# Branch gates and merge gates as one stage of seven-product units

**Trace summary.** How to read it: one execution, slowest core, us unless ns; L and a number is a source line. 1 busy time by engine, 2 the same in 40 slices (tenths; PEclk the granted TensorE clock), 3 DMA queues, 4 the chain that set the end, 5 groups by cost and what they waited for, 6 DMA issues and landing times. The chain is left out here.

```text
span 4045.0 us, 48831 instructions
## 1 busy us (share of the span) xinstructions
PE 3812.3 (94%) x18971; PEld 1966.4 (49%) x18971; DVE 2105.6 (52%) x3541; ACT 1295.2 (32%) x2539; POOL 725.0 (18%) x660
## 2 busy tenths in 40 slices
PE   6999899999799989999999989898999999999998
PEld 3444354444577764444444434343554355555443
DVE  7688426653566655222216867523455543443378
ACT  3333123464455547201110001111231355555400
POOL 0000010000666640022213332213110000000032
PEclk7999999999999999999999999999999999999999
DMA  5122673567654544222324633321111100000133
GB/s 188 48 50 47 112 158 103 117 118 126 180 175 159 168 142 145 79 68 83 135 83 146 227 111 129 110 83 63 47 37 34 33 1 8 8 1 6 52 130 109
DMA packets 590152, 386.33 MB, mean 96 GB/s; under 512 B 412019, under 2 KB 525783, under 8 KB 586979
## 3 DMA queue, kind: packets, MB, share of 16 engines
q1 hardware_dynamic: 573059, 315.57, 28.3%
q0 software_dynamic: 10336, 42.47, 2.9%
q10 hardware_dynamic: 6528, 25.17, 1.6%
HBM read 252.59 MB, written 130.55 MB: 95 GB/s over the span
## 5 line engine op out<-in xcount | busy, mean ns | idle before, releaser
L632 PE MATMUL bank<-uT,front_W 128*128 128x512 f32 (+1 forms) x1216 | 489.4, 564 | 4.8 <-ACT front_b_ L839 4.8
L564 PE MATMUL bank<-uT,front_W 128*128 128x512 f32 (+1 forms) x896 | 363.7, 564 | 0.0
L632 PEld LDWEIGHTS bank<-uT,front_W 128*128 128x128 f32 x1216 | 233.2, 193 | 252.5 <-issue 246.1
L564 PEld LDWEIGHTS bank<-uT,front_W 128*128 128x128 f32 x896 | 170.5, 191 | 182.8 <-issue 179.6
L3227 PE MATMUL bank<-kT,attn_qT 96*128 96x512 f32 (+3 forms) x640 | 248.4, 541 | 7.4 <-ACT kT L3278 6.8
L1614 PE MATMUL bank<-uT 128*128 128x512 f32 x512 | 225.5, 599 | 4.3 <-PEq L1183 4.3
L3300 ACT ACTIVATE attn_pT<-bank 128x512 f32<-128x512 f32 (+1 forms) x288 | 157.5, 574 | 125.1 <-PE bank L3242 123.6
L3227 PEld LDWEIGHTS bank<-kT,attn_qT 96*128 96x128 f32 x640 | 114.5, 191 | 130.4 <-issue 74.6
L1313 POOL TENSOR_TENSOR scan_U<-scan_U,gla_w 128x512 f32<-128x512 f32 x144 | 146.7, 1039 | 167.9 <-DVE scan_U L1501 167.9
L3255 PE MATMUL bank<-attn_pT,uT 128*64 128x256 f32 (+1 forms) x1152 | 169.3, 389 | 6.4 <-ACT attn_pT L3300 6.4
L3342 DVE TENSOR_SCALAR_CACHE_REDUCE attn_sc_big<-bank 128x512 f32<-128x512 f32 (+1 forms) x208 | 125.9, 626 | 73.0 <-PE bank L3227 71.0
(11 more groups left out here) (546 smaller groups left out, 6988.6 us busy)
## 6 DMA issues: line engine op xcount, KB each, us to landing
scan_gq<-gla_asks_keys_values SPq DMA_DIRECT2D x36, 768.0 KB, 7.4
scan_dq<-delta_qkv SPq DMA_DIRECT2D x32, 768.0 KB, 6.2
merge_gates<-merge_r ACTq DMA_DIRECT2D x16, 1024.0 KB
uT<-merge_gates SPq DMA_DIRECT2D x16, 1024.0 KB, 8.4
gla_asks_keys_values<-front_a SPq DMA_DIRECT2D x14, 1152.0 KB, 11.0
front_W<-in_w_in SPq DMA_DIRECT2D x28, 512.0 KB, 10.5
delta_qkv<-front_b_ SPq DMA_DIRECT2D x8, 1152.0 KB, 10.0
gla_asks_keys_values<-front_b_ SPq DMA_DIRECT2D x8, 1152.0 KB, 17.8
```

What stands on the lines that cost most here:

```text
L564: m = pe.matmul(bank[:, conv_bank(f, b), 0:n], W[:, f % 2, k, :], uT[:, k, t0:t0 + n], start=(k == 0), stop=(k == KT - 1))
L632: mm = pe.matmul(bank[:, b, 0:n], W[:, s, k, :], uT[:, k, t0:t0 + n], start=(k == 0), stop=(k == KT - 1))
```

**Old kernel.**

| what | value |
|---|---|
| time, median of 3 runs | 4045.88 us (4044.51 to 4048.13) |
| time of the profiled execution | 4046.67 us |
| its span | 4045.0 us |
| TensorE (PE) busy | 3812.3 us, 94% |
| VectorE (DVE) busy | 2105.6 us, 52% |
| ScalarE (ACT) busy | 1295.2 us, 32% |
| GpSimd (POOL) busy | 725.0 us, 18% |
| HBM traffic | 95 GB/s over the span |
| first and last start of a branch-gate matmul | 1500.0 and 1742.4 us |
| first merge-gate matmul | 1745.14 us |

**Task.**

```python
# 2048 tokens, model width 1024, 4 heads of 128 in each of two branches
def rms_norm_gated(o, gain, gate):
    o = o * lax.rsqrt(jnp.mean(o * o, axis=-1, keepdims=True) + RMS_EPS) * gain
    return o.reshape(*o.shape[:-2], -1) * jax.nn.silu(gate)

def merge_branches(o_a, o_b, p, a_norm_l, b_norm_l, w_a_out_l, w_b_out_l, w_out_l):
    y_a = rms_norm_gated(o_a, a_norm_l, p['a_gate']) @ w_a_out_l
    y_b = rms_norm_gated(o_b, b_norm_l, p['b_gate']) @ w_b_out_l
    gates = jax.nn.sigmoid(p['merge'].reshape(*p['merge'].shape[:-1], N_BRANCH, D_MODEL))
    return (gates[..., 0, :] * y_a + gates[..., 1, :] * y_b) @ w_out_l
```

**Modification.** Both stages become one, `phase_gates`, of 24 units of 256 columns by 1024 tokens: 8 for the branch gates, then the 16 for the merge gates. Each unit is seven products of four matmuls. Branch units take pairs of column blocks, and the token half changes as in `BRANCH`; where a unit has the same columns as an earlier one, it keeps or remakes the weight sums from it (`SUMS`). There is one set of weight sums `S` in place of two, and one set of token sums `T1`, `T2`, `T4` in tiles of their own (the third difference overwrites a quarter of `uT`); `T1`, `T2`, `T4` are made again by VectorE at each change of the half. The 32 groups of scan outputs are spread over product steps: three groups for two products up to the 18th, then one a product. The sum of forward and backward output goes from VectorE to GpSimd. The square is written to `other`, so a load into a slot of `other` waits for the row sums of two groups before, no longer for the addition. The turned groups have two PSUM banks and the products six.

```diff
-def phase_branch_gates(chip, uT, w_in, so, a_norm_g, b_norm_g, yT, y_d, y_saved, wg_saved, WM, wm_saved):
+def phase_gates(chip, uT, w_in, so, a_norm_g, b_norm_g, yT, y_d, y_saved, w_loaded, WM, w_a_out, w_b_out, sig_d):
...
+    BRANCH = [(0, 0), (1, 0), (1, 1), (0, 1), (2, 1), (3, 1), (3, 0), (2, 0)]
...
+    SLOT = [0, 1, 1, 0, 1, 0, 0, 1] + [n % 2 for n in range(NM)]
+    SUMS = ["new", "new", "", "again", "new", "new", "", "again"] + ["new"] * NM
+    TURNS = [v for v in range(1, UNITS) if half_of(v) != half_of(v - 1)]
+    LOADS = [(1, None), (4, 2), (5, 3)] + [(v, v - 2) for v in range(NBU, UNITS)]
...
+    early_step = 18
+    slot_of = lambda k: 2 * k // 3 if k < early_step else k - early_step // 3
+    steps_at = lambda x: [k for k in range(ALL + 3) if slot_of(k) == x]
...
             def outputs(i):
                 br, n = group(i)
                 if i >= 4:
                     sp.wait_ge(TT.sem, TT.at(i - 4, "turned"))
                 if i >= 2:
-                    sp.wait_ge(DS.sem, DS.at(i - 2, "sum"))
+                    sp.wait_ge(DI.sem, DI.at(i - 2, "ss"))
                 for d, dst in enumerate((o[:, i % 4], other[:, i % 2])):
                     sp.dma_start(dst, so[br, d][:, n * GC:(n + 1) * GC, :]).then_inc(o_loaded[i % 4], 16)
...
+            weights(0)
+            for x in range(7 * UNITS):
+                for i in steps_at(x):
                     if i < ALL:
-                        outputs(i)
...
+                        pool.wait_ge(o_loaded[i % 4], i // 4 * 32 + 32)
+                        pool.tensor_tensor(o[:, i % 4], o[:, i % 4], other[:, i % 2], ALU.add).then_inc(GS("sum"), 1)
+                if x % 7 == 6 and x // 7 + 1 < UNITS:
+                    weights(x // 7 + 1)
...
+            def product(v, name, left, right):
+                x = 7 * v + PRODUCTS.index(name)
+                if x >= 6:
+                    reader, value = taken[PRODUCTS[(x - 6) % 7]]
+                    pe.wait_ge(reader.sem, reader.at((x - 6) // 7, value))
+                for k in range(H):
+                    mm = pe.matmul(bank[:, spot(v, name), :], left[:, k, :], right[:, k, :], start=(k == 0), stop=(k == H - 1))
+                mm.then_inc(T(name), 1)
+                for k in steps_at(x):
+                    if k >= 3:
+                        turned(k - 3)
...
+                product(v, "m1", w11, u(g, LO, 0))
+                product(v, "m2", w12, u(g, HI, 0))
+                if SUMS[v] == "new":
+                    pe.wait_ge(GW.sem, GW.at(n, "s3"))
...
+                product(v, "m6", S[:, 1], T2)
+                product(v, "m7", s3, u(g, LO, 1))
...
             def norm(i):
                 if i < ALL:
-                    act.wait_ge(DS.sem, DS.at(i, "sum"))
-                    if i >= 2:
-                        act.wait_ge(DI.sem, DI.at(i - 2, "ss"))
-                    act.activation(sq[:, i % 2], o[:, i % 4], ACT.Square).then_inc(AQ("sq"), 1)
+                    act.wait_ge(GS.sem, GS.at(i, "sum"))
+                    act.activation(other[:, i % 2], o[:, i % 4], ACT.Square).then_inc(AQ("sq"), 1)
...
+            difference(0)
+            second_sum(0)
+            first_sum(0, 0)
+            for x in range(7 * UNITS):
+                v, i = divmod(x, 7)
+                for k in steps_at(x):
+                    norm(k)
+                if x == 1:
+                    last_sum(0)
+                if x == 3:
+                    difference(1)
...
+                combine(v, PRODUCTS[i])
```

More of the change, by code:

```diff
@@ L1543, in phase_branch_gates @@
     ALL = 2 * NG
+    COLS = DM // (2 * P)
+    BRANCH = [(0, 0), (1, 0), (1, 1), (0, 1), (2, 1), (3, 1), (3, 0), (2, 0)]
+    NBU = len(BRANCH)
+    NM = 2 * 2 * COLS
+    UNITS = NBU + NM
+    half_of = lambda v: BRANCH[v][1] if v < NBU else (v - NBU) // (2 * COLS)
+    SLOT = [0, 1, 1, 0, 1, 0, 0, 1] + [n % 2 for n in range(NM)]
+    SUMS = ["new", "new", "", "again", "new", "new", "", "again"] + ["new"] * NM
+    TURNS = [v for v in range(1, UNITS) if half_of(v) != half_of(v - 1)]
+    LOADS = [(1, None), (4, 2), (5, 3)] + [(v, v - 2) for v in range(NBU, UNITS)]
+    arrivals = {}
+    for n, (v, after) in enumerate(LOADS):
+        arrivals[v] = 16 * (2 + sum(SLOT[w] == SLOT[v] for w, a in LOADS[:n]))
+    early_step = 18
+    slot_of = lambda k: 2 * k // 3 if k < early_step else k - early_step // 3
+    steps_at = lambda x: [k for k in range(ALL + 3) if slot_of(k) == x]
     with ExitStack() as st:
@@ L1546, in phase_branch_gates @@
         sem = lambda n: chip.semaphore("gates_" + n)
-        W = [uT[:, :, s * P:(s + 1) * P] for s in range(2)]
+        W = [uT[:, :, 0:2 * P], WM]
+        S = sb("S", [P, 3, H, P])
+        T1, T2, T4 = (sb(n, [P, H, BANK]) for n in ("T1", "T2", "T4"))
         o = sb("o", [P, 4, GC, P])
         other = sb("other", [P, 2, GC, P])
-        sq = sb("sq", [P, 2, GC, P])
         ss = sb("ss", [P, ALL, 4, GC])
-        silu = sb("silu", [P, 2, SEQ])
+        r = sb("r", [P, 2, 2, PAIR])
+        kept = sb("kept", [P, BANK])
@@ L1553, in phase_branch_gates @@
         gain = sb("gain", [P, 2])
-        w_loaded = wg_saved
         o_loaded = [sem(f"o_loaded{s}") for s in range(4)]
-        gain_loaded = sem("gain_loaded")
-        T = Stages(sem("pe_stage"), " ".join(f"proj{b}" for b in range(NB)))
+        gain_loaded, wy_loaded, y_loaded = sem("gain_loaded"), sem("wy_loaded"), sem("y_loaded")
+        stored = [sem(f"stored{s}") for s in range(2)]
+        spot = lambda v, name: (7 * v + PRODUCTS.index(name)) % 6
+        T = Stages(sem("pe_product"), " ".join(PRODUCTS))
@@ L1558, in phase_branch_gates @@
         TT = Stages(sem("pe_turned"), "turned")
-        A = Stages(sem("act_stage"), " ".join(f"silu{b}" for b in range(NB)))
+        GW, GA = Stages(sem("pool_weights"), "s1 s2 s3 s4"), Stages(sem("pool_weights_again"), "s2 s1 s4")
+        GS = Stages(sem("pool_sums"), "sum")
+        A, AS = Stages(sem("act_kept"), "s1"), Stages(sem("act_gates"), "gate0 gate1")
         AQ, AR = Stages(sem("act_squares"), "sq"), Stages(sem("act_roots"), "rinv")
         AT = Stages(sem("act_turned"), "turned")
-        DS = Stages(sem("dve_sums"), "sum")
+        D3, DT = Stages(sem("dve_differences"), "t3"), Stages(sem("dve_tokens"), "t2 t1 t4")
@@ L1563, in phase_branch_gates @@
+        DC = Stages(sem("dve_product"), "c11 u2 u3 u4 c22 c12 c21")
         DI = Stages(sem("dve_norms"), "ss eps inv")
         DO = Stages(sem("dve_scaled"), "o")
-        DY = Stages(sem("dve_y"), " ".join(f"y{b}" for b in range(NB)))
+        DY = Stages(sem("dve_y"), "y")
+        taken = {"m1": (A, "s1"), "m2": (DC, "c11"), "m6": (DC, "u2"), "m7": (DC, "u3"), "m5": (DC, "c22"), "m3": (DC, "c12"),
+                 "m4": (DC, "c21")}
         block = st.enter_context(nc.Block())
         group = lambda i: (i // NG, i % NG)
-        turned = lambda B: (2 * B - 2, 2 * B - 1) if 1 <= B <= ALL // 2 else ()
@@ L1574, in _, with weights @@
         @block.sync
         def _(sp):
[L1576 to L1581, removed]
+            def weights(n):
+                v, after = LOADS[n]
+                if after is not None:
+                    sp.wait_ge(T.sem, T.at(after, "m4"))
+                if v < NBU:
+                    p = BRANCH[v][0]
+                    c = (C_AGATE if p < HEADS // 2 else C_BGATE - HD) + 2 * p * P
+                else:
+                    br, j = divmod((v - NBU) % (2 * COLS), COLS)
+                    c = C_MERGE + br * DM + j * 2 * P
+                sp.dma_start(W[SLOT[v]], w_in[:, c:c + 2 * P].rearrange("(k p) n -> p k n", p=P)
+                             ).then_inc(w_loaded[SLOT[v]], 16)
@@ L1587, in outputs, with save @@
                 if i >= 2:
[L1588 removed]
+                    sp.wait_ge(DI.sem, DI.at(i - 2, "ss"))
                 for d, dst in enumerate((o[:, i % 4], other[:, i % 2])):
                     sp.dma_start(dst, so[br, d][:, n * GC:(n + 1) * GC, :]).then_inc(o_loaded[i % 4], 16)
[L1591 to L1592 removed]
+            def save(v):
+                p, g = BRANCH[v]
+                sp.wait_ge(DY.sem, DY.at(v, "y"))
+                for f in range(2 * p, 2 * p + 2):
+                    sp.dma_start(y_d[f], yT[:, f, PAIR:SEQ]).then_inc(y_saved[f // HEADS], 16)
@@ L1593, in _ @@
+            for br, gn in enumerate((a_norm_g, b_norm_g)):
+                sp.dma_start(gain[:, br:br + 1], gn[0].rearrange("(p a) -> p a", a=1)).then_inc(gain_loaded, 16)
             outputs(0)
             outputs(1)
-            for B in range(NF * NB):
-                for i in (2 * B + 2, 2 * B + 3):
-                    if i < ALL:
-                        outputs(i)
-                if B % NB == NB - 1 and B // NB + 2 < NF:
-                    weights(B // NB + 2)
-            sp.dma_start(WM[:], w_in[:, C_MERGE:C_MERGE + 2 * P].rearrange("(k p) n -> p k n", p=P)).then_inc(wm_saved, 16)
@@ L1602, in _ @@
-            for f in range(NF):
-                sp.wait_ge(DY.sem, DY.at(f, f"y{NB - 1}"))
```

(137 more changed lines are left out.)

245 lines of the change are left out of this document (65 added, 180 removed).

**Outcome.** The kernel needs nearly the same time, 0.25% less.

The changed kernel takes 4037.42 us (median of 9 runs, 4033.34 to 4040.35); the kernel before, timed beside it, 4047.56 us (4043.71 to 4051.86). The ratio is 0.9975, 95% interval 0.9966 to 0.9984: faster by 10.1 us or 0.25%, where 20 us or 0.5% were forecast. The time is inside the range given, the gain is half of the one forecast.

What follows compares the result with a forecast made beforehand. The prediction took TensorE to set the time where the change acts. 34 us removed less 17 us given back, about 17 us, and a few us more from the clock gave 4026 us, range 4008 to 4046.

Steps and rivals of the forecast that it cites:

- What is removed: 34 us: Branch gates on TensorE: 224 matmuls for 256 save 28.2 us; with the stage border gone, 34 us off the path.
- the border between the stages: Between branch and merge gates: TensorE's restart of 2.1 us and 4.0 us wait for the first weight sums go.
- What is given back in waits: 17 us: TensorE waiting for turned groups of scan outputs in the early product steps: 17 us taken off the gain.
- 6 us at the start: Stage start: GpSimd's four weight sums and VectorE's three token sums precede early-needed turned groups; 6 us of TensorE waiting.
- a loop of loads: Refilling `other` (load, sum, square, row sum) takes 3.5 us a group against 2.9; 18 groups cost TensorE 11 us.
- a few us more as the clock no longer dips at the border: TensorE's clock where the two gate stages met: no dip there any more, a few us more gain.
- The other side: GpSimd and VectorE slow each other, loop 5 us a group: 18 groups cost 38 us, start 8; time 4058 us.

**Why the prediction was half right.**

The main cause of the measured outcome: the seven-product units do remove some 34 us of TensorE's time, but the order in which the groups of scan outputs are put between them makes TensorE wait 21.4 us for turned groups (4.0 before) and run part of the first 60 us at a lower clock. Asking for one group a product instead of three for two products, and for the first three products later, brought the kernel from 4037.4 to 4014.8 us, 0.9926 of the kernel before (0.9910 to 0.9943), and the waits to 5.5 us. That kernel leaves out the gating of the first two units, with VectorE's product kept at its size, so it shows the cause and is no finished version.

- **What is removed: 34 us. Right.** The forecast took 28.2 us for 32 matmuls and 6.1 us for the border between the stages. A matmul at full clock takes 0.86 us, so 27.5 us; both waits at the border are gone from the trace. With the groups asked for later and evenly, and two units not gated, the stage was 35.8 us shorter than before. Without any groups the 24 units ran with one wait of 1.0 us inside them.
- **What is given back in waits: 17 us. Right in size, by luck; the reason held only in part.** The waits for turned groups rose by 17.4 us. The forecast had 6 us at the start and 11 us from a loop of loads that takes 3.5 us a group against 2.9 asked for. The two waits at the start were 7.4 us. Then came a hole that the forecast did not have, 7.0 us at the change of the first unit, where the next group's addition stands behind four weight sums on GpSimd; all other waits, which were to be the loop's, came to 7.0 us together. Nor was the loop the one limit. At the fast pace, from the first to the fifteenth turned group, a group came every 4.1 us where TensorE's own work for it is 2.7 us; with eight slots for the loads, so that most of the early ones came long before they were needed, a group still came only every 3.6 us and the waits were still 20.2 us. Take one limit away and the next one, GpSimd and VectorE in each other's way, takes its place: a scaling of VectorE then took 1.62 us where it takes 0.66. What removed most of the waits was asking for less. The kernel before had asked for two groups in eight matmuls, 3.9 us a group, and waited 4.0 us; with one group for each product, 3.9 us too, the changed kernel waited 9.1 us for turned groups, and 5.5 us when they came three products later.
- **The clock: "a few us more as the clock no longer dips at the border". This step failed.** The dip at the border did go (2.9 us), but the new waits brought 5.5 us of it elsewhere, two slowed products and three slowed turns: by the durations of slowed products and turns the changed kernel loses 8.6 us to the clock in this stage, the kernel before 5.7 us. A gain of some 3 us was forecast and a loss of 2.9 us came, 6 of the 10 us by which the forecast was too good. Spreading GpSimd's weight sums over the steps, so that the 7 us hole became waits of 1.6 and 1.2 us, showed the cost apart from the waiting: waits for turned groups fell by 2.4 us only, the stage by 6.1 us, and the granted clock from 1530 to 1560 us rose from 0.92 to 1.00.
- **The rest.** 0.7 us are the matmul's price, and about 3 us lie outside the stage in the pair of traces. 1.9 us of these are the attention part, whose code is unchanged and which takes either some 589.9 or some 591.6 us in the traces; what the others come from stays open.
- **The other side**, a loop of 5 us a group, did not come: the groups came every 4.1 us, and the waits were spread over 13 turns, none over 4.6 us. GpSimd and VectorE did slow each other, as this side had it.

**What to carry to other kernels.**

Work that TensorE takes from other engines in its own fixed order has a price set by where it stands, not by how much there is: 32 groups cost 21.4 us of waiting when three were asked for in two products from the third product on, and 5.5 us when one was asked for in each, starting three products later (with two units left ungated). Before making a feeding chain faster, ask whether it may simply be asked for later; making one link faster, or two, moved the waits by 1 to 3 us here. And count a wait of TensorE with what follows it: 2.4 us less of waiting made the stage 6.1 us shorter when a hole of 7 us in it had been cut into two short waits, most of the difference because the clock stayed up.

**What the runs showed of the hardware.**

- GpSimd and VectorE take turns when both work on SBUF operands, and the wait for the other is inside the recorded duration. The start of the stage in the changed kernel:

```profile
1501.24 2.29 DVE L1837 TENSOR_TENSOR uT<-uT 128x2048 f32<-128x2048 f32 x1 [2.90 <-PEq L1183]
...
1501.97 2.69 POOL L1681 TENSOR_TENSOR gates_S<-uT 128x512 f32<-128x512 f32 x1 [2.04 <-POOLq L1183]
...
1503.57 3.24 DVE L1841 TENSOR_TENSOR gates_T<-uT 128x2048 f32<-128x2048 f32 x1
...
1504.74 3.19 POOL L1683 TENSOR_TENSOR gates_S<-gates_S,uT 128x512 f32<-128x512 f32 x1
...
1506.84 3.24 DVE L1845 TENSOR_TENSOR gates_T<-uT,gates_T 128x2048 f32<-128x2048 f32 x1
...
1507.89 3.31 POOL L1684 TENSOR_TENSOR uT<-uT 128x512 f32<-128x512 f32 x1
...
1511.17 1.26 POOL L1688 TENSOR_TENSOR gates_S<-uT,gates_S 128x512 f32<-128x512 f32 x1
```

VectorE's instruction takes 2.29 us where it comes first (the first line) and GpSimd's 1.26 us where it has no company (the last). The ends alternate, at 1503.53, 1504.66, 1506.81, 1507.93, 1510.08 and 1511.20 us: 1.1 us apart where GpSimd's comes next and 2.15 us where VectorE's does, nearly their own lengths. So the 3.24 us hold about 1.1 us of waiting and the 3.2 to 3.3 us about 2 us, and side by side the two engines took 9.96 us for three instructions each, which one after the other would be 10.65 us. Even an instruction of 128x4 elements is caught: it took 0.17 us when alone, and 370 ns on average. Later in the same timeline:

```profile
1540.01 1.27 POOL L1702 TENSOR_TENSOR gates_o<-gates_o,gates_other 128x512 f32<-128x512 f32 x1 [1.22 <-DMA gates_other<-mixer_outputs]
...
1540.20 1.11 DVE L1820 TENSOR_SCALAR gates_ss<-gates_ss 128x4 f32<-128x4 f32 x1
```

GpSimd's addition ends at 1541.28 us and the small instruction at 1541.31 us. The Trainium skill ("SBUF — State Buffer", Who interferes with whom) says that the two engines share one pair of ports as an exclusive lock. It also says that, against a VectorE instruction in a two-port mode, whoever issues first has the pair for the whole instruction. The traces agree with a lock in both places: the ends alternate in the first, and in the second the small instruction ends when the addition does that began before it. VectorE's combinations of a PSUM bank with an SBUF tile kept their 0.69 us beside the same GpSimd work, and so did the row sum (0.68 us). By the same section a VectorE instruction with at most one SBUF input outside the two-port modes, and a row sum, don't ask for the shared pair.

- Two longer waits close together lowered the granted clock, shorter ones in the same place didn't: 0.76 from 1550 to 1560 us with waits of 2.37 and 4.59 us, 1.00 with waits of 1.6 and 1.2 us. The first 16 instructions of the stage took 8.80 us in four of the kernels and 10.02 to 10.05 us in the three others, with nothing changed for them. That cost no time, as the next product waits for weight sums in any case and started 9.8 to 9.9 us after the first in all seven; but it is inside every figure for the clock from 1500 us on.
